# Attention scores of two heads as 64-row matmuls on the two row halves of TensorE

**Profiler page.** The page is one execution under the profiler, slowest core; times in us unless marked ns, Lnnn a source line. Parts: engine busy times, 40 slices in busy tenths (PEclk is TensorE's granted clock), DMA queues, the critical chain, the costliest instruction groups (busy, mean ns, idle before and its releaser), DMA issues.

```text
span 458.8 us, 7252 instructions; the slowest of 8 cores (455.7 to 458.8 us)
## 1 busy us (share of the span) xinstructions
PE 439.2 (96%) x2878; PEld 365.7 (80%) x2878; DVE 300.4 (65%) x457; ACT 235.9 (51%) x403; POOL 171.2 (37%) x97
## 2 busy tenths in 40 slices
PE   5799999999999999999899999999999999999996
PEld 4779898888878899998899999999999775433331
DVE  2869756889989969879799998655463345211100
ACT  3844556777687766358677777453542134110000
POOL 0212332133033203123399999868685300000000
PEclk9799999999999999999999999999999999999999
DMA  7995362407322340249977677767987999999994
GB/s 142 340 308 197 140 231 91 138 17 190 139 85 54 139 137 2 94 175 301 343 282 261 212 261 223 254 258 236 314 314 254 290 348 346 350 344 350 337 328 154
DMA packets 18289, 103.01 MB, mean 225 GB/s; under 512 B 2208, under 2 KB 4656, under 8 KB 6992
## 3 DMA queue, kind: packets, MB, share of 16 engines
q1 hardware_dynamic: 18224, 102.53, 67.2%
q10 hardware_dynamic: 32, 0.02, 0.0%
HBM read 102.23 MB, written 0.31 MB: 223 GB/s over the span
## 4 chain that ended last, share of the span: by engine, by line
PE 68%; DVE 12%; DMA 9%; ACT 8%; issue 3%; SPq 0%; POOL 0%; DVEq 0%
PE ps L1355 23%; PE ps L1356 10%; DMA raw<-tiles 9%; PE ps L1540 8%; ACT p_t L661 3%; PE ps L1263 3%; PE ps L1264 3%; PE ps L1265 3%; PE ps L1612 2%; DVE den L980 1%; ACT k_hl L638 1%; DVE q_ll L952 1%; PE ps L1247 1%; PE ps L1248 1%; PE ps L1249 1%
## 5 line engine op out<-in xcount | busy, mean ns | idle before, releaser
L483 POOL TENSOR_TENSOR w_lo<-raw,w_hi 128x768 fp32r<-128x768 f32 (+2 forms) x47 | 118.9, 2532 | 74.7 <-ACT w_hi L559 74.1
L559 ACT ACTIVATE w_hi<-raw 128x2048 fp32r<-128x2048 f32 x47 | 89.6, 1910 | 35.7 <-PE ps L1356 31.0
L832 DVE TENSOR_TENSOR w_lo<-raw,w_hi 128x1280 fp32r<-128x1280 f32 (+2 forms) x47 | 87.6, 1865 | 25.5 <-ACT w_hi L559 25.4
L1355 PE MATMUL ps<-xg_hl,w_hi 128*128 128x384 f32 x256 | 73.6, 360 | 2.6 <-DVE w_lo L832 1.8
L1355 PE MATMUL ps<-r_hl,w_hi 128*128 128x384 f32 x256 | 72.9, 359 | 0.0
L1356 PE MATMUL ps<-xg_hl,w_lo 128*128 128x192 f32 x256 | 64.1, 250 | 0.0
L1356 PE MATMUL ps<-r_hl,w_lo 128*128 128x192 f32 x256 | 64.1, 250 | 0.0
L503 POOL TENSOR_TENSOR k_hl<-c_n,k_hl 64x512 fp32r<-64x512 f32 x16 | 20.6, 1286 | 86.2 <-ACT k_hl L638 84.6
L1355 PEld LDWEIGHTS ps<-xg_hl,w_hi 128*128 128x128 f32 x256 | 48.0, 188 | 3.6 <-DVE w_lo L832 2.3
L1356 PEld LDWEIGHTS ps<-r_hl,w_lo 128*128 128x128 f32 x256 | 48.9, 191 | 0.0
L1356 PEld LDWEIGHTS ps<-xg_hl,w_lo 128*128 128x128 f32 x256 | 48.9, 191 | 0.0
(11 more groups left out here) (244 smaller groups left out, 931.1 us busy)
## 6 DMA issues: line engine op xcount, KB each, us to landing
raw<-tiles SPq DMA_DIRECT2D x88, 1024.0 KB, 10.9
bias<-c_rows SPq DMA_DIRECT2D x8, 512.0 KB, 8.1
x_in<-x SPq DMA_DIRECT2D x2, 512.0 KB, 9.4
x_in<-x SPq DMA_DIRECT2D x1, 768.0 KB, 12.2
h<-x SPq DMA_DIRECT2D x1, 768.0 KB, 17.8
hk<-ext SPq DMA_DIRECT2D x2, 384.0 KB, 10.6
raw<-tiles SPq DMA_DIRECT2D x2, 256.0 KB, 10.3
ctemp<-consts SPq DMA_DIRECT2D x1, 480.0 KB, 10.0
```

The costliest lines, as they stand in the source:

```text
L483: G.tensor_tensor(w_lo[split_slot(t)][:, c], raw[raw_slot(t)][:, c], w_hi[split_slot(t)][:, c].bitcast(F32), ALU.subtract).then_inc(lo_poo ...
L559: A(w_hi[split_slot(t)][:], raw[raw_slot(t)][:], ACT.Copy).then_inc(w_hi_ready, 1)
L832: V.tensor_tensor(w_lo[split_slot(t)][:, c], raw[raw_slot(t)][:, c], w_hi[split_slot(t)][:, c].bitcast(F32), ALU.subtract).then_inc(lo_dve, 1)
L1355: mm(dst, st_hi, mv, start=start, stop=False)
```

**Starting point.**

| | before |
|---|---|
| device time, median of 2 runs | 461.68 us (461.24 to 462.13) |
| the profiled execution: time | 460.6 us |
| the profiled execution: span, slowest core | 458.8 us |
| PE (TensorE) busy | 439.2 us (96%) |
| DVE (VectorE) busy | 300.4 us (65%) |
| ACT (ScalarE) busy | 235.9 us (51%) |
| POOL (GpSimd) busy | 171.2 us (37%) |

**Task.**

```python
def _fox_attention(h, w_in, b_f, g_q, g_k, w_out):
    proj = h @ w_in
    q = _rmsnorm(proj[..., :hw].reshape(bsz, seq, FOX_HEADS, HEAD_DIM), g_q)
    k = _rmsnorm(proj[..., hw:2 * hw].reshape(bsz, seq, FOX_HEADS, HEAD_DIM), g_k)
    v = proj[..., 2 * hw:3 * hw].reshape(bsz, seq, FOX_HEADS, HEAD_DIM)
    log_f = jax.nn.log_sigmoid(proj[..., 3 * hw:] + b_f)
    c = jnp.cumsum(log_f, axis=1).transpose(0, 2, 1)
    ...
        s = jnp.einsum('bqhd,bkhd->bhqk', q[:, t0:t1], k[:, :t1]) * scale
        s = s + c[:, :, t0:t1, None] - c[:, :, None, :t1]
        s = jnp.where(mask, s, -jnp.inf)
        p = jax.nn.softmax(s, axis=-1)
        outs.append(jnp.einsum('bhqk,bkhd->bqhd', p, v[:, :t1]))
```

**Patch.** The key tile `k_hl` now holds high and low parts of both heads in separate planes, head 0 in partitions 0 to 63 and head 1 in 64 to 127, and the query tile `q_hl` likewise. Score matmuls contract over 64 rows and alternate between the heads. The masks are added by 64-row matmuls too, the diagonals by one matmul for each block and head over both key blocks. The unit of the max pass and of the exponentials is a block of both heads instead of a head. The raw keys and queries have two buffers, and several operations of ScalarE, VectorE and GpSimd change their place.

```diff
-        MAX_BLOCKS = ((1, 0), (1, 1), (0, 1), (0, 0))
+        BLOCK_ORDER = (1, 0)
...
             def k_low(i):
-                pool.wait_ge(lo_pool, AHEAD + max(i - 1, 0))
-                for e in range(2):
-                    own, other = slice(HD * e, HD * e + HD), slice(HD - HD * e, P - HD * e)
-                    pool.wait_ge(k_hi_ready, 2 * i + e + 1)
-                    if e:
-                        pool.wait_ge(k_lo_ready, 2 * i + 1)
-                    G.tensor_tensor(k_hl[other, i % 2, e, :], c_n[own, 0:T], k_hl[own, i % 2, e, :].bitcast(F32),
-                                    ALU.subtract).then_inc(k_lo_ready, 1)
+                pool.wait_ge(k_hi_ready, i + 1)
+                G.tensor_tensor(k_hl[:, i % 2, 1, :], c_n[:, 0:T], k_hl[:, i % 2, 0, :].bitcast(F32),
+                                ALU.subtract).then_inc(k_lo_ready, 1)
             k_low(0)
-            pool.wait_ge(k_lo_ready, 2)
+            pool.wait_ge(k_lo_ready, 1)
             for i in range(PAIRS):
+                low(i + AHEAD)
                 if i + 1 < PAIRS:
+                    pool.wait_ge(den_done, i + 1)
                     k_low(i + 1)
-                    pool.wait_ge(k_lo_ready, 2 * i + 4)
-                low(i + AHEAD)
             low(OA0 + 3)
             low(UA0)
...
             def qk_square(i):
                 act.wait_ge(qk_copied, i + 1)
-                A(c_sq[:], c_raw[:], ACT.Square).then_inc(qk_squared, 1)
+                A(c_sq[:], c_raw[i % 2][:], ACT.Square).then_inc(qk_squared, 1)
                 act.wait_ge(qk_squared, i + 1)
                 if i == 0:
                     act.wait_ge(negc_turned, 1)
-                else:
-                    act.wait_ge(qk_normed, i)
-                A(c_hi[:], c_sq[:], ACT.Copy).then_inc(c_hi_ready, 1)
+                A(c_hi, c_sq[:], ACT.Copy).then_inc(c_hi_ready, 1)
...
-            def max_diag(i, n):
-                e = HEAD_ORDER[n]
-                act.wait_ge(max_found, 2 * i + n + 1)
-                A(diag[:, i % 2, e, 0:OWN], ident[:, 0:OWN], ACT.Copy, scale=neg_max[:, i % 2, e, 0:1])
-                A(diag[:, i % 2, e, OWN:W], ident, ACT.Copy, scale=neg_max[:, i % 2, e, 1:2]).then_inc(diag_ready, 1)
             def qk_high(i):
                 act.wait_ge(qk_normed, i + 1)
                 if i >= 2:
                     act.wait_ge(scored, 2 * (i - 1))
-                for e in range(2):
-                    own, other = slice(HD * e, HD * e + HD), slice(HD - HD * e, P - HD * e)
-                    A(k_hl[own, i % 2, e, :], c_n[own, 0:T], ACT.Copy).then_inc(k_hi_ready, 1)
-                if i:
-                    max_diag(i - 1, 0)
-                for e in range(2):
-                    own, other = slice(HD * e, HD * e + HD), slice(HD - HD * e, P - HD * e)
-                    A(q_hh[own, i % 2, e, :], c_n[own, T:T + W], ACT.Copy).then_inc(q_hi_ready, 1)
-                    A(q_hh[other, i % 2, e, :], c_n[own, T:T + W], ACT.Copy).then_inc(q_hi_ready, 1)
+                A(k_hl[:, i % 2, 0, :], c_n[:, 0:T], ACT.Copy).then_inc(k_hi_ready, 1)
+                A(q_hl[:, i % 2, 0, :], c_n[:, T:T + W], ACT.Copy).then_inc(q_hi_ready, 1)
+            def max_diag(i, n):
+                b = BLOCK_ORDER[n]
+                act.wait_ge(max_found, 2 * i + n + 1)
+                c = slice(OWN, W) if b else slice(0, OWN)
+                for e in HEAD_ORDER:
+                    ins = A(diag[:, i % 2, e, c], ident[:, 0:c.stop - c.start], ACT.Copy, scale=neg_max[:, i % 2, e, b:b + 1])
+                ins.then_inc(diag_ready, 1)
             def exps(i, n):
-                e = HEAD_ORDER[n]
+                b = BLOCK_ORDER[n]
                 act.wait_ge(scored, 2 * i + n + 1)
                 if i:
...
                 if i + 1 < PAIRS:
                     qk_rstd_steps(i + 1)
                 high(i + AHEAD)
+                if i:
+                    o_high(i - 1)
+                max_diag(i, 0)
+                max_diag(i, 1)
+                if i + 2 < PAIRS:
+                    qk_square(i + 2)
+                exps(i, 0)
+                exps(i, 1)
                 if i + 1 < PAIRS:
                     qk_high(i + 1)
-                else:
-                    max_diag(i, 0)
-                max_diag(i, 1)
-                if i:
-                    o_high(i - 1)
-                exps(i, 0)
-                if i + 2 < PAIRS:
-                    qk_square(i + 2)
-                exps(i, 1)
             high(OA0 + 3)
             high(UA0)
             o_high(PAIRS - 1)
...
             def qk_raw(i):
                 dve.wait_ge(tile_used, AT["qk", i] + 1)
-                if i:
-                    dve.wait_ge(qk_normed, i)
-                V.tensor_tensor(c_raw[:, 0:T], bank(0), x_r[:], ALU.mult)
+                raw_kq = c_raw[i % 2]
+                V.tensor_tensor(raw_kq[:, 0:T], bank(0), x_r[:], ALU.mult).then_inc(qk_part, 1)
                 V.tensor_tensor(c_sq[:, 0:2 * W].rearrange("p (a n) -> p a n", a=2), bank(1, 0, 2 * W).rearrange("p (a n) -> p a n", a=2),
                                 x_r[:, None, W0:T].to_broadcast([P, 2, W]), ALU.mult).then_inc(qk_part, 1)
-                dve.wait_ge(qk_part, i + 1)
-                V.tensor_tensor(c_raw[:, T:T + W], c_sq[:, 0:W], c_sq[:, W:2 * W], ALU.add).then_inc(qk_copied, 1)
+                dve.wait_ge(qk_part, 2 * i + 2)
+                V.tensor_tensor(raw_kq[:, T:T + W], c_sq[:, 0:W], c_sq[:, W:2 * W], ALU.add).then_inc(qk_copied, 1)
...
             def qk_norm(i):
                 if i:
-                    dve.wait_ge(k_lo_ready, 2 * i)
-                    dve.wait_ge(q_lo_ready, 4 * i)
-                V.scalar_tensor_tensor(out=c_n[:, 0:T], in0=c_raw[:, 0:T], scalar=half_gains[:, G_KA:G_KA + 1],
+                    dve.wait_ge(k_lo_ready, i)
+                    dve.wait_ge(q_lo_ready, i)
+                V.scalar_tensor_tensor(out=c_n[:, 0:T], in0=c_raw[i % 2][:, 0:T], scalar=half_gains[:, G_KA:G_KA + 1],
                                        in1=c_y[:, 0:T], op0=ALU.mult, op1=ALU.mult)
-                V.scalar_tensor_tensor(out=c_n[:, T:T + W], in0=c_raw[:, T:T + W], scalar=half_gains[:, G_QA:G_QA + 1],
+                V.scalar_tensor_tensor(out=c_n[:, T:T + W], in0=c_raw[i % 2][:, T:T + W], scalar=half_gains[:, G_QA:G_QA + 1],
                                        in1=c_y[:, T:T + W], op0=ALU.mult, op1=ALU.mult).then_inc(qk_normed, 1)
             def q_low(i):
-                for e in range(2):
-                    own, other = slice(HD * e, HD * e + HD), slice(HD - HD * e, P - HD * e)
-                    dve.wait_ge(q_hi_ready, 4 * i + 2 * e + 2)
-                    for half in (own, other):
-                        V.tensor_tensor(q_ll[half, i % 2, e, :], c_n[own, T:T + W], q_hh[own, i % 2, e, :].bitcast(F32),
-                                        ALU.subtract).then_inc(q_lo_ready, 1)
+                dve.wait_ge(q_hi_ready, i + 1)
+                V.tensor_tensor(q_hl[:, i % 2, 1, :], c_n[:, T:T + W], q_hl[:, i % 2, 0, :].bitcast(F32),
+                                ALU.subtract).then_inc(q_lo_ready, 1)
             def maxima(i):
                 dve.wait_ge(bias_landed, 16 * (i + 1))
-                for n, e in enumerate(HEAD_ORDER):
+                for n, b in enumerate(BLOCK_ORDER):
                     dve.wait_ge(max_scored, 2 * i + n + 1)
-                    for block, keys_n in enumerate((3 * P, T)):
-                        s = bank(4 + 2 * e + block, 0, keys_n)
+                    keys_n = T if b else 3 * P
+                    for e in HEAD_ORDER:
+                        s = bank(4 + 2 * e + b, 0, keys_n)
                         ins = V.tensor_tensor_reduce(out=s, in0=s, in1=bias[:, i % 2, e, 0:keys_n], scale=-1.0, scalar=-4 * MASK_NEG,
-                                                     op0=ALU.add, op1=ALU.min, accum_out=neg_max[:, i % 2, e, block:block + 1])
+                                                     op0=ALU.add, op1=ALU.min, accum_out=neg_max[:, i % 2, e, b:b + 1])
                     ins.then_inc(max_found, 1)
             def probs_sum(i):
...
                     outs(i - 1)
                 if i + 1 < PAIRS:
                     qk_refine(i + 1)
-                if i + 1 < PAIRS:
-                    qk_norm(i + 1)
                 maxima(i)
                 if i + 2 < PAIRS:
                     qk_raw(i + 2)
                 elif i + 2 == PAIRS:
                     v_store(3)
+                if i + 1 < PAIRS:
+                    qk_norm(i + 1)
+                if i + 2 < PAIRS:
+                    sq_low(i + 2)
+                low(i + AHEAD)
+                probs_sum(i)
                 if i:
                     o_low(i - 1)
-                low(i + AHEAD)
-                if i + 2 < PAIRS:
-                    sq_low(i + 2)
-                probs_sum(i)
                 if i + 1 < PAIRS:
                     q_low(i + 1)
             low(OA0 + 3)
...
                 if first == 0:
```

(124 more changed lines are left out.)

**After the run.** Slower: a run takes 0.53% more time than it did.

| | before | after |
|---|---|---|
| device time, median | 461.51 us (461.00 to 462.37, 10 runs) | 464.34 us (462.96 to 524.56, 12 runs) |
| the same, runs that the ratio uses | 461.51 us (10 runs) | 463.96 us (462.96 to 465.33, 10 runs) |
| ratio | | 1.0053 (95% interval 1.0038 to 1.0068) |
| profiled execution: time, span | 460.6 us, 458.8 us | 462.96 us, 461.2 us |
| PE busy | 439.2 us | 438.2 us |

In some executions of either kernel the cores of one die, or of both, show a lower granted clock and a longer span: two runs of after (485.1 and 524.56 us) are left out of the ratio for it, the first three experiments, in which cores 4 to 7 were so throughout, are read by the spans of cores 0 to 3, and the last two, in which both dies were so, decide nothing.

The account below looks back on a forecast made before the run. TensorE was taken to set the pace, VectorE close behind; TensorE's floor of 14.3 us plus 0.3 of waits gave 14.6 a pair, 1.3 less, some 10.5 over eight pairs: 451 us, range 445 to 459.

Parts of the forecast that it names:

- the gain of a typical step: First layer's attention: a pair of heads takes about 14.6 us, 1.3 less; over eight pairs some 10.5 us.
- the stages behind just start earlier: Stages behind the first layer's attention: they only start earlier, after some 10.5 us saved over eight pairs.
- Row halves overlap: Max pass and scores on TensorE: matmuls on opposite row halves overlap, saving some 1.1 us a pair.
- The 4.3 us: Old max pass and scores on TensorE: about 1.2 us and 3.6 a pair, half a microsecond of the scores waiting.
- The forecast's other way out: Scores and max pass: row-half matmuls run one after the other, over 1 us more a pair, 469 us; no separate chance.
- Length of a step: One pair of heads in the first layer's attention: from 15.93 us to about 14.6.
- 0.3 us of waits: Each pair's step: in-order waits between engines, the keys' squares now ahead of the exponentials, add some 0.3 us.
- VectorE's need: VectorE in each pair's step: loses three of four low-part subtractions of 351 ns, floor falls to about 13.6 us.

Follow-up runs that it names:

- the first three experiments: Changed kernel, low-part subtraction ahead of sums in last two steps: 449.4 us; changed kernel, zeros multiplied in TensorE's waits: 456.8; old kernel, subtraction behind sums: 470.8.
- the last two: Repeats on all eight cores: changed kernel with subtraction ahead of sums, 472.7 us; changed kernel with zeros in the waits, 480.9; old kernel alongside, 483.4.

**Why the prediction was wrong.**

It forecast 451 us, 10.5 us less than before; the median is 464.3 us, and the ratio to before is 1.0053, half a per cent more.

- **The step that failed: the gain of a typical step, 1.3 us, was multiplied by eight pairs, "and the stages behind just start earlier".** By the start of the seventh pair the changed kernel was 11.0 us ahead, and at the MLP behind the eighth it was 1.3 us late. The main cause of the outcome lies in these last two steps. There the output projection waits for VectorE's low part of the attention output, which the diff moves behind the sums of the exponentials. TensorE stands idle 4.35 and 4.13 us, and then works at half its clock. With that subtraction alone put ahead of the sums again in these two steps of the changed kernel, the slowest of cores 0 to 3 took 449.4 us instead of 461.6. With the subtraction alone put behind the sums in the same two steps of the old kernel, it took 470.8 us instead of 459.1. The line was in the diff, and the wait's condition was in the program; the prediction looked at what fills a step in the middle, where no engine reads this value until the last two steps.
- **The clock was not in the sum.** The prediction had no term for what a wait does to the work behind it. When TensorE multiplied zeros through the two waits, with the late subtraction kept, the slowest of cores 0 to 3 took 456.8 us instead of 461.6: about 4.8 us of the loss are the clock, and the remaining 7.4 I put down to the waits.
- **Row halves overlap: right.** A pair's max pass (the pass that finds the row maxima) and scores were to take 3.2 us, 4.3 less 1.1; they take 3.35 (0.85 and 2.50). The 4.3 us were misread: of the scores' 3.6 us half a microsecond was taken off as waiting, but the wait of 0.56 us ends where those 3.6 begin, and only one of 0.23 us, ahead of the second head's scores, lies in them. From the right 4.6 us the saving is 1.2. The forecast's other way out, halves that run one after the other and cost over 1 us more a pair, is refuted by 24 score matmuls of 192 columns in 1.58 us, where at the old 110 ns each they would take 2.64. The Trainium skill says in "TensorEngine Tiling (Array Packing)", section Key Properties, that different tiles can load weights and multiply in parallel; the trace agrees, with 66 ns a matmul where the 128-row ones of the same 192 columns followed each other at 110 ns.
- **Length of a step: the mechanism right, the gain sized too small.** The step was to shrink from 15.93 to 14.6 us, with 0.3 us of waits left in it; it is 14.11 us and the profile shows none. VectorE's need was sized at 13.6 us and is 12.7 of 14, and TensorE no longer waits for the diagonals that ScalarE makes. The first five steps gain 7.4 us (77.93 to 70.55 from the first pair to the sixth).
- **The last pairs gain little even when put right.** With the subtraction ahead of the sums, the stretch from pair 6 to the MLP takes 33.4 us where it took 34.5 before. So the eight steps then gain about 10 us together. That this is close to the 10.5 forecast is in part luck, for the spread is another: 1.5 us in each of the first five steps, 1.8 in the sixth, and half a microsecond in each of the last two.

**What to carry to other kernels.**

When the order of an engine is changed in a loop, go through the first and last passes by themselves: an operation without an urgent reader in the middle can be what another engine waits for at the end. An operation whose inputs are ready does not belong behind one that waits for the present step. And price a wait of TensorE with what comes behind it: here 8.5 us of idle time, with work at half the clock behind them, brought a loss of some 5 us more.

**What the runs showed of the hardware that was not expected.**

- TensorE's granted clock fell from full to half (1.00 to 0.50) in the changed kernel's waits of 4.35 and 4.13 us, and in, or right behind, waits of 3.50 and 3.30 us in the old kernel with the subtraction put behind the sums. Around waits of 0.56 us in the unaltered old kernel, and of 0.55 us in the changed one with the subtraction put ahead of the sums, it stayed at 1.00. The Trainium skill, "TensorE: Matmul & The Clock Gate", Part 1 on the HAM clock gate, says that an idle array's clock is gated to half rate; the trace agrees, with a granted clock of 0.50.
- Multiplying zeros was enough to keep the granted clock at 1.00: 23 matmuls of 384 columns, put into the first wait of the changed kernel, filled 4.18 us of it.
- One subtraction on VectorE, the low part of the attention output, took 0.35 us in the changed kernel and up to 1.35 us in the old one, at the same 128x192. In the old kernel's trace it was long where GpSimd was making a weight's low part: it took 1.02 us from 97.54 us on, beside GpSimd's 96.79 to 98.35, and 1.35 us from 179.56 on, beside 179.15 to 180.70, and both times it ended 0.21 us behind GpSimd. From 192.84 us on, with GpSimd idle, it took 0.36 us. That GpSimd held it up fits these rows, and was not tried by itself.
